# Selection of experts for X: one-hots in 4-token chunks among the next tile's top-k steps, gates applied on ScalarE

**Trace summary.** One profiled execution on the slowest core, in us unless ns is written; L12 is line 12 of the kernel. 1 busy time (PEld: TensorE's weight loads), 2 busy tenths in 40 slices (PEclk: granted clock), 3 DMA queues, 4 the chain that ended last, 5 costly groups with the idle time before them and its releaser, 6 DMA issues. The chain is left out here.

```text
span 6812.2 us, 71658 instructions
## 1 busy us (share of the span) xinstructions
PE 5307.0 (78%) x24102; PEld 4078.6 (60%) x24102; DVE 4542.0 (67%) x7376; ACT 1493.8 (22%) x2162; POOL 1249.4 (18%) x792
## 2 busy tenths in 40 slices
PE   7787798889755538888888877987885346999998
PEld 5375784336644426666766645833474335999997
DVE  1347524853388689999999952258444887777776
ACT  1131311202211212222222212121021112333333
POOL 0002000410023104444444400005000330111110
PEclk8787898899877769999999988988997677999999
DMA  5142321112232329999999932211121116777775
GB/s 195 72 136 68 103 86 56 37 62 62 73 118 88 117 100 385 391 387 391 389 390 388 389 121 87 86 34 47 52 77 53 49 49 208 272 276 273 272 275 199
DMA packets 346755, 1177.10 MB, mean 173 GB/s; under 512 B 26476, under 2 KB 157837, under 8 KB 277455
## 3 DMA queue, kind: packets, MB, share of 16 engines
q1 hardware_dynamic: 272914, 638.83, 27.8%
q0 software_dynamic: 73728, 536.90, 20.4%
HBM read 1112.72 MB, written 62.91 MB: 173 GB/s over the span
## 5 line engine op out<-in xcount | busy, mean ns | idle before, releaser
L1749 POOL DMA_INDIRECT arena<-in_peer_uv,kept x512 | 752.6, 1470 | 2070.6 <-DVE arena L1864 1655.7
L212 PE MATMUL psum<-v_ring_hi,w_hi 128*128 128x512 f32 x1536 | 642.8, 419 | 251.1 <-DVE w_lo L1841 251.1
L212 PE MATMUL psum<-h_hi,u_ring_hi 128*128 128x384 f32 x2048 | 700.7, 342 | 11.7 <-DVE ring_lo L1820 6.5
L212 PE MATMUL psum<-h_hi,ring_lo 128*128 128x384 f32 x2048 | 694.4, 339 | 0.0
L212 PE MATMUL psum<-h_lo,u_ring_hi 128*128 128x384 f32 x2048 | 693.8, 339 | 0.0
L1864 DVE SCALAR_TENSOR_TENSOR arena<-arena 128x1024 f32<-128x1024 f32 x512 | 635.0, 1281 | 19.1
L212 PE MATMUL psum<-ring_lo,w_hi 128*128 128x512 f32 x1536 | 630.4, 410 | 0.0
L212 PE MATMUL psum<-v_ring_hi,w_lo 128*128 128x512 f32 x1536 | 626.1, 408 | 0.0
L1852 DVE CUSTOM_DVE_ANT_0 arena<-arena 128x1024 f32<-128x1024 f32 x512 | 605.0, 1218 | 0.0
L1613 POOL TENSOR_TENSOR arena<-arena 128x1024 f32<-128x1024 f32 x96 | 259.5, 2703 | 1470.5 <-DVE arena L1592 1470.5
L212 PEld LDWEIGHTS psum<-v_ring_hi,w_hi 128*128 128x128 f32 x1536 | 303.6, 198 | 350.1 <-issue 289.6
(11 more groups left out here) (319 smaller groups left out, 10001.5 us busy)
## 6 DMA issues: line engine op xcount, KB each, us to landing
kept<-in_mix SPq DMA_DIRECT2D x312, 512.0 KB, 3.6
kept<-in_peer_u SPq DMA_DIRECT2D x256, 512.0 KB, 6.5
kept<-in_peer_uv SPq DMA_DIRECT2D x256, 512.0 KB, 4.9
kept<-in_ada SPq DMA_DIRECT2D x96, 512.0 KB, 4.5
gate_scratch<-arena SPq DMA_DIRECT2D x6, 8192.0 KB, 30.6
arena<-gate_scratch SPq DMA_DIRECT2D x128, 384.0 KB, 7.7
arena<-in_k_dft_x SPq DMA_DIRECT2D x6, 2048.0 KB, 14.2
spec_scratch<-arena SPq DMA_DIRECT2D x4, 2048.0 KB, 8.5
```

Source lines behind the costliest of these rows:

```text
L212: done = pe.matmul(out, lhs[x], rhs[y], start=first and j == 0, stop=last and j == 2)
L1749: pool.indirect_dma_start(rows[q % NBUF], None, peer_uv, bass.IndirectOffsetOnAxis(ap=row_id[q % G][:, q // G:q // G + 1], axis=0))\
```

**Starting point.**

| what | us |
|---|---|
| median of 3 runs | 6825.98 (6810.97 to 6829.18) |
| the profiled execution: its time, its span | 6813.95, 6812.2 |
| starts of the scores' copy, tiles 0 to 3, layer 0 | 1866.77, 1996.24, 2128.31, 2261.82 |
| the same, layer 1 | 5232.38, 5361.45, 5494.59, 5627.31 |
| busy over the span: PE, DVE, ACT, POOL | 5307.0, 4542.0, 1493.8, 1249.4 |
| granted clock, top-k of layer 1's first tile (5228 to 5284) | 0.56 |
| granted clock, its one-hots (5284 to 5351) | 0.79 |
| DVE busy in these two stretches | 48.56 of 56.00, 56.98 of 67.00 |

**Reference program.**

```python
def peer_ffn(h, w_q, sub_keys, u_tab, v_tab):
    ...
    s = jnp.einsum('thpd,hpkd->thpk', q, sub_keys.astype(jnp.float32))
    s_top, i_top = lax.top_k(s, PEER_TOPK)
    cand_s = s_top[:, :, 0, :, None] + s_top[:, :, 1, None, :]
    cand_i = i_top[:, :, 0, :, None] * PEER_NKEYS + i_top[:, :, 1, None, :]
    best_s, best_j = lax.top_k(cand_s.reshape(T, PEER_HEADS, -1), PEER_TOPK)
    experts = jnp.take_along_axis(cand_i.reshape(T, PEER_HEADS, -1), best_j, axis=-1)
    gates = jax.nn.softmax(best_s, axis=-1)
    ...
```

**Change tried.** The one-hots of tile n are made in 32 chunks of 4 tokens, each chunk placed between two steps of the top-k of tile n + 1 (`hots` in `pick`). VectorE makes the one-hot of j in all chunks and that of i in every fourth. In the other chunks ScalarE makes the scaled one-hot of i itself, token by token: the distance |iota - i| (Abs with a bias by partition), then Relu(w - w * distance) with scale and bias by partition; in every fourth chunk it scales VectorE's one-hot (Copy with a scale by partition). GpSimd has no part in it any more. Both one-hots have two buffers of one chunk. The gate block is two halves of 64 tokens, each stored by itself. The loops over tiles and chunks are unrolled, the scores read the queries in place, and the modulation's blocks go between chunks.

```diff
-            q_s = area(small, 8, P)
+            CHUNKS = 32
...
+            picked_t = area(small, 5, 128)
+            at_i, at_j, weight, minus_i, minus_w = (picked_t[:, n, :] for n in range(5))
...
-            hot_i, hot_j = (area(a + 2048 * n, 2, 8 * NK) for n in range(2))
-            hot_i, hot_j = (v.rearrange("p g (t n) -> p g t n", n=NK) for v in (hot_i, hot_j))
-            match = area(a, 8, TOPK, TOPK)
+            cand2 = area(a, 8, 256)
+            match = area(a + 2048, 8, TOPK, TOPK)
+            hot_i, hot_j = (area(M0 + 4096 + 1024 * n, 2, 4, NK) for n in range(2))
...
+            def compared(n):
+
+                return n % 4 == 3
...
-                    def store(tt):
-                        sp.wait_ge(act_b.sem, act_b.at(32 * tt + 32))
-                        sp.dma_start(gate_d[:, :, ds(P * tt, P)].rearrange("i p t -> p i t"), gate_block)\
-                          .then_inc(store_done.sem, 16)
...
+                    def store(t, half):
+                        sp.wait_ge(act_b.sem, act_b.at(CHUNKS * t + 16 * half + 16))
+                        sp.dma_start(gate_d[:, :, P * t + 64 * half:P * t + 64 * half + 64].rearrange("i p t -> p i t"),
+                                     gate_half[half]).then_inc(gate_stored[half].sem, 16)
...
+                    for n in range(nt):
+                        if with_ada:
+                            load(n, 0, 7)
+                        if 0 < n <= dense:
+                            store(n - 1, 0)
+                        if with_ada:
+                            load(n, 7, 12)
+                        if 0 < n <= dense:
+                            store(n - 1, 1)
...
+                    def gates(t, n):
+                        if n == 0:
+                            pe.wait_ge(act_a.sem, act_a.at(2 * t + 3))
+                        pe.wait_ge(dve_b.sem, dve_b.at(CHUNKS * t + n + 1))
+                        pe.wait_ge(weighted.sem, weighted.at(CHUNKS * t + n + 1))
+                        if n >= 4:
+                            pe.wait_ge(act_b.sem, act_b.at(CHUNKS * t + n - 3))
+                        for q in range(4):
+                            last = pe.matmul(ps[:, n % 4, q * P:(q + 1) * P], hot_j[:, n % 2, q, :], hot_i[:, n % 2, q, :],
                                              start=True, stop=True)
...
+                    for n in range(1, nt):
+                        scores(n)
+                        if n <= dense:
+                            turn(n - 1)
+                            for k in range(CHUNKS):
+                                gates(n - 1, k)
+                                if with_ada and 4 <= k < 28 and k % 2:
+                                    j = (k - 5) // 2
+                                    pe_ada_block(pe, 3 * n, j // 4, j % 4)
...
+                    def distances(t, n):
+
+                        if not compared(n):
+                            act.wait_ge(pe_b.sem, pe_b.at(max(0, CHUNKS * t + n - 1)))
+                            for q in range(4):
+                                at = 4 * n + q
+                                act.activation(hot_i[:, n % 2, q, :], iota, ACT.Abs, bias=minus_i[:, at:at + 1])
+
+                    def weigh(t, n):
+
+                        if compared(n):
+                            act.wait_ge(equal_ready.sem, equal_ready.at((CHUNKS // 4) * t + compared_before(n)))
+                        for q in range(4):
+                            at = 4 * n + q
+                            x = hot_i[:, n % 2, q, :]
+                            if compared(n):
+                                last = act.activation(x, x, ACT.Copy, scale=weight[:, at:at + 1])
+                            else:
+                                last = act.activation(x, x, ACT.Relu, scale=minus_w[:, at:at + 1], bias=weight[:, at:at + 1])
+                        last.then_inc(weighted.sem, 1)
+
+                    def keep(t, n):
+                        half, at = n // 16, 4 * (n % 16)
+                        if at == 0:
+                            act.wait_ge(gate_stored[half].sem, gate_stored[half].at(16 * t))
+                        act.wait_ge(pe_b.sem, pe_b.at(CHUNKS * t + n + 1))
+                        act.activation(gate_half[half][:, :, at:at + 4], ps[:, n % 4, :].rearrange("p (t i) -> p i t", t=4), ACT.Copy)\
+                           .then_inc(act_b.sem, 1)
+
+                    copy_scores(0)
+                    if with_ada:
+                        act_ada(act, 0)
+                    exponentials(0)
+                    for n in range(1, nt):
+                        copy_scores(n)
+                        if n > dense:
+                            exponentials(n)
+                            continue
+                        act.wait_ge(turned.sem, turned.at(n))
+                        distances(n - 1, 0)
+                        for k in range(CHUNKS):
+                            act.drain()
+                            if k + 1 < CHUNKS:
+                                distances(n - 1, k + 1)
+                            weigh(n - 1, k)
+                            if k > 0:
+                                keep(n - 1, k - 1)
+                            if with_ada and k in (13, 21, 29):
+                                act_ada_row(act, 3 * n, (k - 13) // 8)
+                            if k == 27:
+                                exponentials(n)
+                        keep(n - 1, CHUNKS - 1)
...
+                    def hots(t, first, end):
+
+                        if t < 0 or t >= dense:
+                            return
+                        for n in range(first, end):
+                            if n == 0:
+                                dve.wait_ge(pe_c.sem, pe_c.at(t + 1))
+                                dve.wait_ge(pe_b.sem, pe_b.at(CHUNKS * t))
+                                dve.tensor_copy(picked_t[:, 0:3, :].rearrange("p a b -> p (a b)"), ps[:, 4, 0:384])
+                                dve.tensor_scalar(minus_i, ps[:, 4, 0:P], -1.0, None, ALU.mult)
+                                dve.tensor_scalar(minus_w, ps[:, 4, 2 * P:3 * P], -1.0, None, ALU.mult)
+                                dve.drain().then_inc(turned.sem, 1)
+                            dve.wait_ge(pe_b.sem, pe_b.at(max(0, CHUNKS * t + n - 1)))
+                            at = slice(4 * n, 4 * n + 4)
+                            if compared(n):
+                                dve.tensor_tensor(hot_i[:, n % 2], iota4, at_i[:, at].unsqueeze(2).broadcast_to([P, 4, NK]),
+                                                  ALU.is_equal).then_inc(equal_ready.sem, 1)
+                            dve.tensor_tensor(hot_j[:, n % 2], iota4, at_j[:, at].unsqueeze(2).broadcast_to([P, 4, NK]),
+                                              ALU.is_equal).then_inc(dve_b.sem, 1)
+
+                    def pick(n):
+
+                        o = n - 1
+                        hots(o, 0, 1)
+                        dve.wait_ge(act_a.sem, act_a.at(2 * n + 1))
                         dve.memset(total, 0.0)
 
                         for h in range(8):
                             for r in range(2):
                                 dve.max(top[:, h, r, 0:8], sc[:, h, r, :])
+                            if h == 4:
+                                hots(o, 1, 2)
                         dve.drain()
                         for h in range(8):
                             for r in range(2):
                                 dve.match_replace(sc2[:, h, r, :], top[:, h, r, 0:8], sc[:, h, r, :], LOW)
                                 dve.max_index(top_u[:, h, r, 0:8], top[:, h, r, 0:8], sc[:, h, r, :])
+                            hots(o, 2 + h, 3 + h)
                         dve.drain()
                         for h in range(8):
                             for r in range(2):
                                 dve.max(top[:, h, r, 8:16], sc2[:, h, r, :])
+                            if h % 4 == 3:
+                                hots(o, 10 + h // 4, 11 + h // 4)
                         dve.drain()
                         for h in range(8):
                             for r in range(2):
                                 dve.max_index(top_u[:, h, r, 8:16], top[:, h, r, 8:16], sc2[:, h, r, :])
+                            if h % 2 == 1 and h > 1:
+                                hots(o, 11 + h // 2, 12 + h // 2)
 
                         dve.tensor_tensor(cand.rearrange("p h (a b) -> p h a b", b=TOPK),
                                           top[:, :, 0, :].unsqueeze(3).broadcast_to([P, 8, TOPK, TOPK]),
                                           top[:, :, 1, :].unsqueeze(2).broadcast_to([P, 8, TOPK, TOPK]), ALU.add)
                         dve.drain()
...
                             dve.tensor_tensor(match, half_f[:, r].unsqueeze(3).broadcast_to([P, 8, TOPK, TOPK]), iota16, ALU.is_equal)
                             dve.drain()
+                            hots(o, 28 + 2 * r, 29 + 2 * r)
```

(166 more changed lines are left out.)

24 lines of the change are left out of this document (10 added, 14 removed).

**Outcome.** The kernel now needs 0.99% more time.

The changed kernel takes 6887.27 us (median of 4 runs, 6878.21 to 6893.73), the kernel before 6825.83 us (4 runs, 6810.97 to 6829.18). The ratio is 1.0099, with a 95% interval from 1.0080 to 1.0118: about 1% slower. The profiled execution has a span of 6880.0 us, against 6812.2 before, 67.8 us more.

The account below looks back on a forecast made before the run. The prediction took ScalarE and the matmuls waiting for each other at a low clock as the bound: 10 us more for each of six tiles plus 12 for the store, 72 in all, hence 6,898 us, range 6,780 to 6,970.

Parts of the forecast that it names:

- The pace before: Selection of X before the change: top-k and one-hots follow each other, VectorE bounds it, 131.7 us a tile.
- The price of ScalarE's small operations: ScalarE's 224 operations of 128 columns a tile, with the 32 copies: some 96 us a tile.
- The ring of ScalarE and matmuls: ScalarE's distances wait for matmuls, which wait for the Relus just before, with two buffers; 121 to 143 us a tile.
- L: From a product's start to its first copy, with 0.1 us of signal: 1.4 to 2.3 us.
- 142 us a tile: Likeliest time of a tile in the changed selection of X, 10 us more for each of six tiles.
- The clock stays low as the matmuls are spread out: Matrix engine: the spread matmuls keep its clock low, so 142 us a tile is likeliest.
- hand-over: Last copy, scores and turn between tiles: adds about 9 us a tile.
- 12 us for the last half's store in layer 1: Layer 1 waits for the store of the last half: an estimated 12 us.
- The other side: PE at full clock, its latency hidden, ScalarE pacing with 96 + 12 us a tile: about 6,700 us; faster had 0.27.
- The sum of 72 us: Whole kernel: 10 us more for each of six tiles and 12 us for the store, in all 72 us more.

**Why the prediction was right.**

The main cause of the 61 us that the change costs: in the stage that makes the gates, ScalarE and the matrix engine take turns instead of overlapping, and they do so at a low clock of the matrix engine. ScalarE makes the scaled one-hot of a chunk in two steps, distances and Relus. Making the distances for chunk k + 1 needs the buffer that the products of chunk k - 1 still read, and those products can start only after the Relus that ScalarE has just ended. ScalarE stood idle for 224.4 us ahead of its distances. With a third buffer for that one-hot, and nothing else changed, the kernel took 6707.25 us instead of 6887.27, and this idle time all but vanished, with the same work and nearly the same clock. Nor was it the placing of one-hots among the top-k steps: with VectorE comparing the one-hot of i in all chunks there, and ScalarE only scaling it, the kernel took 6635.47 us.

- **The pace before was one tile's top-k plus its one-hots, on VectorE, 131.7 us a tile.** This held: VectorE was busy for 107.5 to 108.1 of 129 to 134 us, and the change did take its load down, to 77 to 79 us in stretches of 133 to 136 us of layer 1, where the forecast had 83 a tile.
- **The price of ScalarE's small operations.** The forecast was some 96 us a tile; the trace has 98.6. Single operations on 128 columns came out at 390 ns with one operand by partition and 480 ns with two, and four of the first in a row took 1.28 us, not four times 390 ns; a plain one before had 0.31 us. The Trainium skill, page "ScalarE: Activation LUTs", section "What ACT_TABLE_LOAD costs", gives 186 ns + 0.833 ns per column, about 93 ns more for each pointer operand, and an overlap of about 93 ns for operations in a row; an estimate from that page is 386 and 479 ns. The trace agrees. By these figures most of the price on so few columns is fixed, an estimated 279 of the 386 ns. A chunk's one-hot took eight operations of 128 columns on ScalarE, 1.28 + 1.63 us, where VectorE makes one (not yet scaled) in a single instruction of 0.69 us.
- **The ring of ScalarE and matmuls: four chunks take 3 L + 10.9 us, where L, from the end of the Relus to the next distances, is 1.4 to 2.3 us; hence 121 to 143 us a tile.** The mechanism was right. In layer 1 L was 2.18 us, near the slow end, and the rest came to 10.3 us instead of 10.9, so that four chunks took 16.8 us and 32 chunks 135. The 142 us a tile of the forecast imply 16.6 us for four chunks, that is an L of 1.9 with the 10.9: two small errors that nearly cancel.
- **The clock stays low as the matmuls are spread out.** In layer 1 the granted clock was 0.50 to 0.53 in the new stretches, where the stage of before had 0.67; four products took 2.05 us there. No run changed the clock alone, but rows at both levels price it. In layer 0, where the full clock was granted, the four products took 1.13 us and a turn of the ring 4.08 us instead of 5.00. With 24 such waits in a tile, the low clock costs an estimated 22 us a tile of layer 1. By this estimate the same ring would take 118 us a tile at the full clock, less than the 132.7 of before: the ring alone does not make the change slower, the ring at the low clock does. With the third buffer a stretch took 105 us at a clock of 0.55, so the low clock without the ring does not ask for 134.
- **142 us a tile, 10 more than before, in both layers.** The sum was fair, the split was not. Layer 1 took 139.8 us a tile, the hand-over between two tiles (last copy, scores, turning the picks) being nearer to 5 than to 9 us. Layer 0 took 147.5: the forecast did not have the modulation's blocks on the ring, and they are, as a block of 3.19 us held the gate matmuls and made ScalarE wait 3.23 instead of 1.7 us. Without the store the two stages grew by 36.7 and 16.2 us, 53 in all, where 60 were forecast.
- **12 us for the last half's store in layer 1.** The wait was there, but longer: 20.7 us. With this store cut to 32 KB the wait fell to 2.2 us and the kernel took 6862.19 us; it lay 42.8 us above the kernel before that ran beside it, where the changed kernel lies 61.4 us above its own, so 18.6 us are gained. The term was too small: the store of a half took 20.8 us, more than half of the 30.6 of the whole block before.
- **What was left out.** 6.8 us were gained between the two stages, in the selection of the other segment.
- **The other side, 6,700 us, if ScalarE were the pace and the latency hidden.** It did not come about with two buffers. It is what a third buffer made of it, 6707.25 us, though not by a full clock, as was supposed: the granted clock was 0.55 in a stretch of layer 1.

The sum of 72 us against 61 is thus made of terms with the right signs: tiles 53 for 60, store 21 for 12, and about 6 us of gain elsewhere that were not counted. That it came within 11 us is in part luck, as the store was put too low and the tiles too high.

**What to carry to other kernels.**

Before work is moved to an idle engine, draw the ring that it joins: which engine frees the buffer that the next piece is written to, and what that engine waits for. If the two alternate, an engine at 94 of 134 us sets the pace without being full. A buffer more opens the ring (here it was worth 180 us), and so does taking work off it: with the comparison back on VectorE in all chunks and still two buffers, the kernel was 252 us faster. Another order of ScalarE's work, the Relus of chunk k ahead of the distances of chunk k + 1, would also put work into the wait; it was not run. Price small operations by their fixed part, each operand by partition included, and see that a store that had a stage of work behind it still has one after the change.

**What was not expected of the hardware.**

- Half a store took more than half the time (size, and median us from issue to landing; the kernel before, the changed kernel, and the store that was cut short):

```profile
gate_scratch<-arena SPq DMA_DIRECT2D x6, 8192.0 KB, 30.6
...
gate_scratch<-arena SPq DMA_DIRECT2D x12, 4096.0 KB, 20.8
...
gate_scratch<-arena SPq DMA_DIRECT2D x1, 32.0 KB, 2.1
```

The block of 8 MB with 512 bytes in a row landed in 30.6 us (median), the halves of 4 MB with 256 bytes in a row in 20.8 us, an estimated 202 GB/s against 274. With the 2.1 us of the store of 32 KB as the fixed part, half the bytes at the same rate would take an estimated 16.4 us, so a fixed part alone hardly explains it. The number of DMA packets under 512 bytes rose from 26,476 to 223,180. The Trainium skill, page "DMA: Bandwidth & Descriptors", section "Specifications", puts the least transfer for line rate at 512 bytes; the trace agrees.
- The granted clock of the matrix engine fell while its busy time in the records rose. The stage of layer 1, before and then in the changed kernel without the wait for the store (columns as above):

```profile
5232.38:5686.40 454.02, 136.34 (x825) 122.21 (x825) 376.04 (x940) 68.63 (x106) 129.73 (x48) 0.67 0.19 55
...
5262.12:5732.50 470.38, 209.17 (x825) 180.99 (x825) 288.88 (x967) 291.98 (x777) 0.00 (x0) 0.53 0.17 45
```

The clock went from 0.67 to 0.53, with PE busy for 136.3 of 454.0 us before and 209.2 of 470.4 after. The products are the same; they only take longer at the lower clock, so more busy time in the records is here no sign of more work, nor of a higher clock.
